# Activation tiles at a pitch of 320 bytes, and output, up and down products issued bank by bank, in a hybrid encoder layer on eight cores

## Time and profile before

| what | value |
|---|---|
| time, median of 3 runs | 785.93 us (785.14 to 787.38) |
| the profiled execution's own time | 787.09 us |
| its span, slowest core | 785.5 us (cores 780.6 to 785.5) |
| TensorE busy | 774.1 us (99%) |
| VectorE busy | 572.5 us (73%) |
| ScalarE busy | 491.0 us (63%) |
| HBM read | 205.39 MB, 263 GB/s over the span |
| granted TensorE clock, slowest core | 0.999 |

### The profile page before, as it was taken

One profiled execution on the slowest core, in us unless ns is written; L12 is line 12 of the kernel. 1 busy time (PEld: TensorE's weight loads), 2 busy tenths in 40 slices (PEclk: granted clock), 3 DMA queues, 4 the chain that ended last, 5 costly groups with the idle time before them and its releaser, 6 DMA issues.

```text
span 785.5 us, 10180 instructions; the slowest of 8 cores (780.6 to 785.5 us)
## 1 busy us (share of the span) xinstructions
PE 774.1 (99%) x3594; PEld 544.6 (69%) x3594; DVE 572.5 (73%) x498; ACT 491.0 (63%) x449; POOL 60.5 (8%) x73
## 2 busy tenths in 40 slices
PE   7999999999999999999999999999999999999997
PEld 5777777787777887887666666666666666666555
DVE  4789998874744555225879888888887888887777
ACT  5678867854343443224777777777777666666564
POOL 1100101031011322000040000000000000000000
PEclk9999999999999999999999999999999999999999
DMA  8995455577854552599999999999999999999981
GB/s 247 326 323 186 131 166 168 170 195 227 229 158 137 172 159 84 152 269 321 336 344 339 326 332 344 337 343 341 332 338 340 344 338 341 327 346 339 345 270 36
DMA packets 33409, 207.32 MB, mean 264 GB/s; under 512 B 4472, under 2 KB 5452, under 8 KB 10192
## 3 DMA queue, kind: packets, MB, share of 16 engines
q1 hardware_dynamic: 30672, 198.76, 77.8%
q0 software_dynamic: 2544, 7.84, 3.8%
q10 hardware_dynamic: 144, 0.08, 0.0%
HBM read 205.39 MB, written 1.26 MB: 263 GB/s over the span
## 4 chain that ended last, share of the span: by engine, by line
PE 85%; SPq 6%; DMA 5%; DVE 1%; ACT 1%; issue 1%; DVEq 0%; ACTq 0%
PE psum L1529 23%; PE psum L1263 22%; PE psum L1471 16%; SPq L523 6%; PE psum L1288 6%; DMA raw<-in_w_down 4%; PE psum L1317 4%; PE psum L1318 4%; PE psum L1319 4%; PE psum L1300 1%; PE psum L1465 1%; DMA raw_context<-in_x_ctx 1%; PE psum L1370 1%; PE psum L1382 1%; PE psum L1441 1%
## 5 line engine op out<-in xcount | busy, mean ns | idle before, releaser
L838 DVE TENSOR_TENSOR lo<-raw,w_hi 128x2048 fp32r<-128x2048 f32 (+3 forms) x121 | 266.6, 2209 | 78.6 <-ACT w_hi L551 78.1
L551 ACT ACTIVATE w_hi<-raw 128x2048 fp32r<-128x2048 f32 (+3 forms) x122 | 219.3, 1802 | 94.9 <-PE psum L1441 28.3
L1471 PE MATMUL psum<-w_hi,h_parts 128*74 128x512 f32 x488 | 124.2, 393 | 2.8 <-DVE lo L838 1.1
L1263 PE MATMUL psum<-x_hi,w_hi 128*128 128x512 f32 x256 | 102.2, 399 | 0.8 <-DVE x_lo L838 0.8
L1471 PEld LDWEIGHTS psum<-w_hi,h_parts 128*74 128x74 f32 x488 | 68.8, 143 | 47.5 <-issue 6.7
L1263 PE MATMUL psum<-x_lo,w_hi 128*128 128x512 f32 x256 | 99.9, 390 | 0.0
L1263 PE MATMUL psum<-x_hi,lo 128*128 128x512 f32 x240 | 93.7, 390 | 0.0
L838 DVE TENSOR_TENSOR lo_r<-raw_r,w_hi 128x2048 fp32r<-128x2048 f32 (+1 forms) x32 | 71.0, 2225 | 14.7 <-ACT w_hi L551 14.6
L1529 PE MATMUL psum<-w_hi,x_hi 128*74 128x512 f32 x256 | 80.2, 394 | 0.0
L1529 PE MATMUL psum<-w_hi,x_lo 128*74 128x512 f32 x256 | 79.9, 393 | 0.0
L551 ACT ACTIVATE w_hi<-raw_r 128x2048 fp32r<-128x2048 f32 (+1 forms) x32 | 59.6, 1864 | 22.0 <-PE psum L1471 10.2
(11 more groups left out here) (288 smaller groups left out, 1071.2 us busy)
## 6 DMA issues: line engine op xcount, KB each, us to landing
raw<-in_w_in SPq DMA_DIRECT2D x36, 1024.0 KB, 8.1
raw<-in_w_down SPq DMA_DIRECT2D x35, 1024.0 KB, 30.1
raw<-in_w_up SPq DMA_DIRECT2D x32, 1024.0 KB, 19.5
raw_r<-in_w_down SPq DMA_DIRECT2D x15, 1024.0 KB, 30.1
raw_r<-in_w_up SPq DMA_DIRECT2D x13, 1024.0 KB, 20.0
raw_x<-in_w_up SPq DMA_DIRECT2D x12, 1024.0 KB, 18.2
raw<-in_w_out SPq DMA_DIRECT2D x8, 1024.0 KB, 7.0
raw_y<-in_w_up SPq DMA_DIRECT2D x4, 1024.0 KB, 22.0
```

The source lines that it names most:

```text
L551: act.activation(WH[i % NW][:, a:b], raw, ACT.Copy).then_inc(hi_done, 1)
L838: dve.tensor_tensor(low, raw, high.bitcast(F32), ALU.subtract).then_inc(lo_done, 1)
L1263: mm = pe.matmul(PS[:, bank, :], w, x[:, k, :], start=(k + p == 0), stop=(k == KT - 1 and p == 2))
L1471: mm = pe.matmul(PS[0:T, 4 + c, :], x, w[:, 512 * c:512 * c + 512], start=False, stop=False)
```

```diff
@@ -22,6 +22,7 @@
 T = 74
+P = 80
@@ -98,7 +99,7 @@
-H_AT = X1_AT + KT * T + HT * T
+H_AT = X1_AT + KT * P + HT * T
@@ -121,7 +122,7 @@
     for e in range(N_XS):
-        group = (XS_AT + CW * e - H_AT) // (2 * HT * T)
+        group = (XS_AT + CW * e - H_AT) // (2 * HT * P)
         if group < NG:
             until[NR + e] = PLACE["w", U_UP + CG * (group + 1)]
@@ -233,19 +234,22 @@
-        X1F = r.sb("x1_t", [128, KT, T])
+        X1F = r.sb("x1_t", [128, KT, P])[:, :, 0:T]
...
-        X1L = r.sb("x1_lo", [128, KT, T], F32R)
+        X1L = r.sb("x1_lo", [128, KT, P], F32R)[:, :, 0:T]
...
-        YL = r.sb("y_lo", [128, KT, T], F32R)
+        YL = r.sb("y_lo", [128, KT, P], F32R)[:, :, 0:T]
+        r.close()
+        r = Region()
+        OUT = r.sb("y_out", [128, KT, T])
...
-        YF = sb("y", [128, KT, T])
+        YF = sb("y", [128, KT, P])[:, :, 0:T]
@@ -282,16 +286,16 @@
-        X1H = r.sb("x1_hi", [128, KT, T], F32R)
+        X1H = r.sb("x1_hi", [128, KT, P], F32R)[:, :, 0:T]
         HF = r.sb("h_t", [128, HT, T])
-        HHL = r.sb("h_parts", [128, NG, 2, HT, T], F32R)
+        HHL = r.sb("h_parts", [128, NG, 2, HT, P], F32R)[:, :, :, :, 0:T]
...
-        GATES_AT = PROBS_AT + 5 * NH * T
+        GATES_AT = -(-(PROBS_AT + 5 * NH * T) // 16) * 16
@@ -326,7 +330,7 @@
-        YH = r.sb("y_hi", [128, KT, T], F32R)
+        YH = r.sb("y_hi", [128, KT, P], F32R)[:, :, 0:T]
@@ -1457,18 +1461,13 @@
                     passes = ((x_hi, WH[s]), (x_hi, lo_of(u, 0, CW)), (x_lo, WH[s]))
-                    if in_parts or last:
-                        for c in range(4):
-                            if in_parts:
-                                pe.wait_ge(lo_done, place_of_bank(u, c) + 1)
-                            for p, (x, w) in enumerate(passes):
-                                mm = pe.matmul(PS[0:T, 4 + c, :], x, w[:, 512 * c:512 * c + 512], start=False, stop=(last and p == 2))
-                            if last and c < 3:
-                                mm.then_inc(bank_done, 1)
-                    else:
+                    for c in range(4):
+                        if in_parts:
+                            pe.wait_ge(lo_done, place_of_bank(u, c) + 1)
                         for p, (x, w) in enumerate(passes):
-                            for c in range(4):
-                                mm = pe.matmul(PS[0:T, 4 + c, :], x, w[:, 512 * c:512 * c + 512], start=False, stop=False)
+                            mm = pe.matmul(PS[0:T, 4 + c, :], x, w[:, 512 * c:512 * c + 512], start=False, stop=(last and p == 2))
+                        if last and c < 3:
+                            mm.then_inc(bank_done, 1)
                     mm.then_inc(unit_done, 1)
@@ -1516,7 +1515,13 @@
                     if n >= 2 and kk == 0:
                         pe.wait_ge(hr, 2 * n - 2)
-                    for j in range(2):
+                    if n:
+                        for c in range(2):
+                            for j in range(2):
+                                k, at = 2 * kk + j, GC * j + 512 * c
+                                for p, (x, w) in enumerate(((X1H, WH[s]), (X1H, lo_of(u, 0, CW)), (X1L, WH[s]))):
+                                    mm = pe.matmul(PS[0:T, bank + c, :], x[:, k, :], w[:, at:at + 512], start=(k + p == 0), stop=(k == KT - 1 and p == 2))
+                    for j in range(0 if n else 2):
```

More of the change, by code:

```diff
@@ L235, in encoder_step @@
         r = Region()
-        X1F = r.sb("x1_t", [128, KT, T])
+        X1F = r.sb("x1_t", [128, KT, P])[:, :, 0:T]
         r.close()
         r = Region()
-        X1L = r.sb("x1_lo", [128, KT, T], F32R)
+        X1L = r.sb("x1_lo", [128, KT, P], F32R)[:, :, 0:T]
         r.close()
         r = Region()
-        YL = r.sb("y_lo", [128, KT, T], F32R)
+        YL = r.sb("y_lo", [128, KT, P], F32R)[:, :, 0:T]
         r.close()
         r = Region()
-        r.sb("before_logf_rows", [128, NA * T])
+        OUT = r.sb("y_out", [128, KT, T])
+        r.close()
+        r = Region()
+        r.sb("before_logf_rows", [128, NA * P])
         LFC = r.sb("logf_rows", [NH, NK])
         r.close()
-        YF = sb("y", [128, KT, T])
+        YF = sb("y", [128, KT, P])[:, :, 0:T]
         r = Region()
@@ L527, in _ @@
                     sp.wait_ge(*((y_odd, 1) if b in Y_ON_ACT else (y_even, {0: 1, 2: 2, 3: 3}[b])))
-                    sp.dma_start(io["o_y"][:, T * k0:T * k1], flat(X1F)[:, T * k0:T * k1]).then_inc(y_out, 16)
+                    sp.dma_start(io["o_y"][:, T * k0:T * k1], flat(OUT)[:, T * k0:T * k1]).then_inc(y_out, 16)
                 sp.wait_ge(y_out, 16 * 5)
@@ L817, in _ @@
                     for k in range(k0, k1):
-                        t = act.activation(X1F[:, k, :], PS[:, b, T * (k - k0):T * (k - k0) + T], ACT.Identity, bias=scalar(V_B2 + k), scale=scalar(V_G2 + k))
+                        t = act.activation(OUT[:, k, :], PS[:, b, T * (k - k0):T * (k - k0) + T], ACT.Identity, bias=scalar(V_B2 + k), scale=scalar(V_G2 + k))
                     t.then_inc(y_odd, 1)
                 act.wait_ge(y_odd, 2)
-                act.dma_start(io["o_y"][:, T * k0:T * k1], flat(X1F)[:, T * k0:T * k1]).then_inc(y_out, 16)
+                act.dma_start(io["o_y"][:, T * k0:T * k1], flat(OUT)[:, T * k0:T * k1]).then_inc(y_out, 16)
             @block.vector
@@ L1135, in _ @@
                     dve.wait_ge(ty, b + 1)
-                    chain(dve.tensor_tensor(X1F[:, k0:k1, :], PS[:, b, 0:T * (k1 - k0)].rearrange("p (k c) -> p k c", c=T), g, ALU.mult))
-                    dve.tensor_tensor(X1F[:, k0:k1, :], X1F[:, k0:k1, :], shift, ALU.add).then_inc(y_even, 1)
+                    chain(dve.tensor_tensor(OUT[:, k0:k1, :], PS[:, b, 0:T * (k1 - k0)].rearrange("p (k c) -> p k c", c=T), g, ALU.mult))
+                    dve.tensor_tensor(OUT[:, k0:k1, :], OUT[:, k0:k1, :], shift, ALU.add).then_inc(y_even, 1)
             @block.gpsimd
```

## The result

| | before | after |
|---|---|---|
| time, median of 5 runs | 785.93 us (784.91 to 787.38) | 790.36 us (789.74 to 791.08) |
| spans of the 8 cores | 780.6 to 785.5 us | 785.7 to 788.2 us |
| TensorE busy, slowest core | 774.1 us | 776.5 us |
| granted TensorE clock, slowest core | 0.999 | 1.000 |

The change makes the kernel slower: the ratio is 1.0057, with a 95% interval of 1.0043 to 1.0071.

The account below looks back on a forecast made before the run. The prediction took the weight stream to bound the kernel from about 360 us on, with only 39 matmuls behind the last arrival on the path. Its terms summed to 0 to -0.1 us, giving 785.7 us, range 782.6 to 788.2 us.

Parts of the forecast that it names:

- the sum of 0 to -0.1 us: Whole kernel: expected time change, from under 0.1 us on the 39 matmuls behind the last arrival; no byte or matmul removed.
- the weight stream sets the end from 360 us on: Output, up and down units: a 1.049 MB unit arrives in 3.07 us, its 12 matmuls take 2.76 us.
- The ring's lead: From about 360 us: TensorE lives off weights loaded ahead, used up near 720 us, then goes at the stream's pace.
- order and alignment leave a matmul of the output, up and down units at 0.229 to 0.231 us: Output, up and down units: from 0.230 us a matmul, a gain of 0.001 us on some 1,500 only means earlier waiting.
- the two yardsticks: Matmul times used as measures: 48 said to be key and query projections, 0.229 us each; last down units, 0.231 us each.
- two raw slots are given up one group earlier and thin the queue: Weight ring: the queue gets thinner without emptying; no time was added for it.
- The strongest way to the other side: Over 1,500 matmuls: an order costing 0.010 us each, against about 5 us of spare TensorE time, would end near 796 us.
- the chance of 0.13 for slower: Whole kernel: chance given to a slower result, beside 0.18 for faster and 0.69 for within 0.3%.

## Why the prediction was wrong: the loss lies in code that the diff does not touch

The cause of the slower time: the tiles that grew from 296 to 320 bytes a row (x1_t, x1_lo, y_lo, y) stand in memory ahead of x_hi and x_lo, and pushed them 384 bytes away from the weights' tile w_hi. The input, key and value projections, whose code is the same, then took longer for each matmul: 232.3 ns instead of 228.2 in the input and key projections, 232.8 instead of 227.3 in the value projections. Summed gap by gap against the kernel before, mean of 8 cores, the first lost 3.0 us and the second 2.0 us; all other gaps up to the 1,700th matmul together gained 0.4 us. So that matmul started 4.6 us later (373.6 against 369.0 us), the last one 4.3 us later, and the time rose by 4.4 us, 785.93 to 790.36. With an unused tile of 384 bytes and nothing else changed the kernel before took 789.63 us against 784.22 on the same chip; with the changed kernel's four tiles back at the old pitch, and all the rest of the change in it, the time was that of before (783.90 against 784.22).

Point by point:

- *That the change acts on the output, up and down units alone: the sum of 0 to -0.1 us has no term for anything ahead of 360 us.* This is the step that failed. That term, put at nothing without a reason, measured 4.6 us. The diff was read by the instructions that it edits; it also edits sizes of allocations, and every tile behind them moves. The forecast looked at addresses only inside the tiles whose pitch changed.
- *That the weight stream sets the end from 360 us on, so that TensorE's pace would not matter.* This failed too; had it held, it would have hidden a loss of such size. The page is of the slowest core, and in that execution core 2 alone had to wait for the stream for long, near its end: the 600 matmuls from number 2,900 took it 141.8 us and core 1 138.6, against 138.2 us on the six others. On core 0 of the kernel before the chain has not one wait for a weight from 600 us to the last down unit:

```profile
600.68 163.17 PE psum L1471 x708
763.85 6.25 PE psum L1465 x27
```

```profile
700.00:750.00 50.00, 50.00 (x218) 31.01 (x217) 41.49 (x19) 34.54 (x18) 0.00 (x0) 1.00 1.00 337
```

  The first two lines hold 735 matmuls in 169.42 us, 230.5 ns each; the third, a window of the same core (its length; busy us and instructions of PE, PEld, DVE, ACT and POOL; granted clock, DMA share, GB/s), shows the DMA engines busy all the while. The ring's lead lasted to the end, so TensorE was the path from first to last, and a delay of 4.6 us at the start of the output stage came out as 4.3 us at the end. Where the step did hold, the loss was indeed hidden: on core 2 the last matmul started 0.2 us later than before (781.4 and 781.6 us), on the other seven 2.9 to 6.3 us later. Busy DMA engines did not prove that anyone waited for them; the waits of several cores would have shown it.
- *That order and alignment leave a matmul of the output, up and down units at 0.229 to 0.231 us.* As an average this held. On core 0 the same 735 matmuls take 169.34 us in the changed kernel, 230.4 ns each:

```profile
606.18 169.34 PE psum L1468 x735
```

  The order alone gave 784.87 us against 784.22, no measurable difference. One of the two yardsticks was misread, though: the 48 matmuls in 10.97 us are a value projection, not the key and query projections. In the changed kernel that same stretch took 11.20 us, so it measured the distance between the operands as well as the pitch and the order.
- *That two raw slots are given up one group earlier and thin the queue.* They are, as limits, but the schedule of slots that the kernel works out is the same, transfer by transfer, in both kernels; nothing changed there.
- *The strongest way to the other side, an order that costs 10 ns a matmul over 1,500.* The time did go to that side, by another way: 4 to 5 ns a matmul in the input, key and value projections, with which the new order has nothing to do. The measured 790.36 us lies above the range of 782.6 to 788.2 us, and the chance of 0.13 for slower was too small, since it weighed only costs in the edited lines.

Where the gain of the new pitch went: part of it exists and is small. With x_hi and x_lo back in place and h_parts at 320 bytes, the 735 last matmuls of core 0 take 168.33 us, 229.0 ns each, 1.1 us less than before:

```profile
601.20 168.33 PE psum L1468 x735
```

The new order gives about half of it back in the up units (22.20 against 22.11 us for 96 matmuls, seven groups, 0.6 us), and the ratio of that kernel to the one before, 0.9998 (0.9987 to 1.0008), cannot tell what is left from nothing. In the changed kernel itself even that part is missing, 230.4 ns. Its rows of h_parts lie at the same four distances from w_hi modulo 256, but in 14 of every 32 down units the lo tile has moved along with them; at distance 0 from w_hi a unit takes 227.2 ns a matmul with a lo tile that stayed and 232.6 ns with one that moved.

What the mechanism inside TensorE or SBUF is stays open. The runs show that the distance between the operands matters and that it repeats at 256 bytes in the projections; they do not show why. No other engine's work is needed for it: between matmul starts of the value projections with no ScalarE, VectorE or GpSimd instruction at work, the spacing rose from 226.7 to 232.6 ns. The Trainium skill says in "SBUF — State Buffer", section "SBUF: two separate sides", that TensorE never waits on anyone on the engine side of SBUF, and the trace agrees: the slower spacing, 232.6 ns, appears where no other engine is at work. The Trainium skill says in "TensorE: Matmul & The Clock Gate", section "Step-by-step: what each phase is for", that loading the next weights does not take read bandwidth from the running matmul. The runs measure spacings and no bandwidth, so they neither show nor contradict that, and whether the weight load plays a part is not shown.

## What to carry to other kernels

A changed tile size is a changed address of everything allocated behind it: list the start of each hot operand before and after, modulo 256 bytes against the operand that it is multiplied with, before costing the edit itself. If a pitch is to be tried, hold the other tiles in place (a filler, or the grown tile last), or the run measures two changes at once. And before TensorE's pace is called harmless because DMA is busy, look at the waits of several cores, not only of the slowest: one core in eight may tell another story than the rest.

## What the runs showed of the hardware that was not expected

- The spacing of back-to-back 512-column matmuls with float32r operands, each with its own load of weights, depends on the distance in SBUF between weights and moving tile. In the input, key and value projections the stationary operand is 128x128. Mean spacing over the stage (first 1,700 matmuls, gaps from 215 to 245 ns, some of other kinds among them): 228.6 ns at a distance of 0 and of 256 bytes modulo 512, 232.2 and 232.3 ns at 384 and at 128, all at a granted clock of 1.00, the 2.4 GHz level. (In the kernel before x_hi starts 31,744 bytes, 62 x 512, behind the first w_hi tile.) Moving all tiles together by 384 bytes changed nothing (228.6 ns).
- With a stationary operand of 128x74 it depends on the distance too. In the down units of the changed kernel with the four tiles back, h_parts starts 15,680 bytes behind x_hi, which is 64 modulo 256, and each row of 320 bytes adds another 64; so the eight rows of a group lie at four distances from w_hi modulo 256. Mean spacing over a unit of 12 matmuls (units 8 to 39, median of the cores): 227.2 ns at 0, 232.4 at 64, 229.8 at 128, 226.7 at 192, the same to 0.1 ns for both rows of each distance. In the changed kernel, whose rows start at 192, the units whose lo tile kept its place come out close to that: 227.2 ns at 0, 231.9 at 64, 230.3 at 128, 227.6 at 192. At the old pitch of 296 bytes single units range from 227.6 to 232.7 ns and average 230.4. A pitch that keeps every row at one of the good distances would be the thing to try; it was not tried here.
